# A two-block float32 forward pass: the MLP norm factor moved behind the product, operands split tile by tile, x fetched first

## What was changed

At the start x is fetched before the columns, the chunks and the constants; the ones come from a memset; the chunk splits and the small sigmoid stand behind the first norm on ScalarE. For the MLP, `hhi` and `hlo` are made of x times gain alone, tile by tile beside the output product, and the norm factor `r` is applied to the inner tiles after relu, before the square; relu moves to VectorE and the square to ScalarE. The mixed tiles are split beside the third gated projection. `group_unit` ends tile by tile in its last two input tiles. The second products of both feed-forwards wait for two inner tiles at a time and use the two halves of the eight banks in turn; their results are taken column by column. In the merge, the branch product stands before the fourth gate. The square root's table is loaded by an instruction of its own, at the head of `root`. The diff, cut to its core:

```diff
     C = {n: consts[:, i, :] for i, n in enumerate(CONSTS)}
-    ident, ones = C["ident"], C["ones"]
+    ident, ones = C["ident"], place("ones", 207.25, [P, P])
     epsc = small[:, 255:256]
...
     def group_unit(q, names, hi, lo, ready, cols=S):
...
         e, held = q.e, [begin(*name) for name in names]
-        order = [(k, i) for k in range(2) for i in range(3)] + [(0, 3), (1, 3)] + [(k, i) for k in range(2, KT) for i in range(4)]
+        order = [(k, i) for k in range(2) for i in range(3)] + [(0, 3), (1, 3)] + [(k, i) for k in range(2, KT - 2) for i in range(4)]
+        order += [(k, i) for i in range(4) for k in range(KT - 2, KT)]
         for k, i in order:
...
         def add(self, q, k):
-            q.wait_ge(*got["consts"].at("in"))
+            q.wait_ge(*set_dve.at("ones"))
             q.wait_ge(*norm_act.at(self.name, "sq", k))
...
         def root(self, q):
+            q.e.preload_act_table(ACT.Sqrt)
             q.wait_ge(*set_dve.at("eps"))
...
     def setup_dve(q):
...
         q.wait_ge(*set_act.at("sigmoid"))
...
     def start_act(q):
-        split_high(q, LEAD)
-        setup_act(q)
-        split_high(q)
         for k in range(KT):
...
         norm_mix.root(q)
+        split_high(q, LEAD)
         for k in range(KT):
             norm_mix.high(q, k, hhi)
+            if k == 0:
+                split_high(q)
+        setup_act(q)
         split_high(q, 3)
...
-    def gated_act(q, name, gate_raw, bias_at, sigs):
+    def gated_act(q, name, gate_raw, bias_at, sigs, beside=None):
         for u in range(KT):
...
             split_high(q)
-
...
+            if beside and u:
+                beside(q, u - 1)
+
+    def gated_dve(q, name, sigs, to, beside=None):
         for u in range(KT):
...
                 q.e.tensor_tensor(resid[:, u, :], resid[:, u, :], to[:], ALU.add).then_inc(*gate_dve.up(name, "add", u))
+                if beside and u:
+                    beside(q, u - 1)
...
+    def mix_high(q, k):
+        q.wait_ge(*gate_dve.at("x_proj", "add", k))
+        q.e.activation(mixhi[:, k, :], resid[:, k, :], ACT.Copy).then_inc(*mix_act.up("hi", k))
+
+    def mix_low(q, k):
+        q.wait_ge(*mix_act.at("hi", k))
+        q.e.tensor_tensor(mixlo[:, k, :], resid[:, k, :], mixhi[:, k, :].bitcast(F32), ALU.subtract).then_inc(*mix_dve.up("lo", k))
+
     def out_act(q):
         split_high(q)
-        for k in range(KT):
-            q.wait_ge(*gate_dve.at("x_proj", "add", KT - 1))
-            q.wait_ge(*used.at("x_proj", KT - 1))
-            q.e.activation(mixhi[:, k, :], resid[:, k, :], ACT.Copy).then_inc(*mix_act.up("hi", k))
+        mix_high(q, KT - 1)
         split_high(q, 3)
...
             q.wait_ge(*mix_dve.at("x", i))
+            q.e.activation(hhi[:, i, :], resid[:, i, :], ACT.Copy, scale=col("g_mlp", i)).then_inc(*norm_act.up("mlp", "hi", i))
             norm_mlp.square(q, i)
...
-        for k in range(KT):
-            q.wait_ge(*used.at("w_out", KT - 1))
-            norm_mlp.high(q, k, hhi)
-            if k == 0:
-                split_high(q)
-            elif k == 1:
-                q.wait_ge(*used.at("ctxk", 0))
-                q.e.activation(kctx[:, 0, :], bank[0][:, 0:M], ACT.Copy).then_inc(*ctx_act.up("k", 0))
-                take(ctx_act, "ctxk", 0)
-            elif k == 2:
-                split_high(q)
-            elif k == 3:
-                q.wait_ge(*used.at("ctxk", 1))
-                q.e.activation(kctx[:, 1, :], bank[1][:, 0:M], ACT.Copy).then_inc(*ctx_act.up("k", 1))
-                take(ctx_act, "ctxk", 1)
-                split_high(q)
-            elif k == 4:
-                split_high(q)
-            elif k == 5:
-                q.wait_ge(*used.at("ctxv", 1))
-                for tt in range(MT):
-                    q.e.activation(vctx[:, tt, :], bank[2 + tt][:, 0:MIX], ACT.Copy).then_inc(*ctx_act.up("v", tt))
-                    take(ctx_act, "ctxv", "rows", tt)
+        split_high(q)
+        for b in range(2):
+            q.wait_ge(*used.at("ctxk", b))
+            q.e.activation(kctx[:, b, :], bank[b][:, 0:M], ACT.Copy).then_inc(*ctx_act.up("k", b))
+            take(ctx_act, "ctxk", b)
+            split_high(q)
+        split_high(q)
+        q.wait_ge(*used.at("ctxv", 1))
+        for tt in range(MT):
+            q.e.activation(vctx[:, tt, :], bank[2 + tt][:, 0:MIX], ACT.Copy).then_inc(*ctx_act.up("v", tt))
+            take(ctx_act, "ctxv", "rows", tt)
...
     def out_dve_program(q):
         e = q.e
-        for k in range(KT):
-            q.wait_ge(*mix_act.at("hi", k))
-            e.tensor_tensor(mixlo[:, k, :], resid[:, k, :], mixhi[:, k, :].bitcast(F32), ALU.subtract).then_inc(*mix_dve.up("lo", k))
+        mix_low(q, KT - 1)
         q.wait_ge(*mod_dve.at("added", 23))
...
             take(mix_dve, "w_out", i)
+            q.wait_ge(*norm_act.at("mlp", "hi", i))
+            e.scalar_tensor_tensor(hlo[:, i, :], resid[:, i, :], col("g_mlp", i), hhi[:, i, :].bitcast(F32), ALU.mult,
+                                   ALU.subtract).then_inc(*norm_dve.up("mlp", "lo", i))
             if i == 2:
...
         norm_mlp.invert(q)
-        norm_mlp.tiles_dve(q, hhi, hlo, lambda k: col("g_mlp", k))
...
-    norm_tokens = Norm("tokens", resid, S, 182, bufs=4)
-
-    def down_unit(q, name, n, nk, hi, lo):
+    norm_tokens = Norm("tokens", resid, S, 182, bufs=4, sums=3)
+
+    def down_unit(q, name, n, nk, b0, hi, lo):
...
         for o in range(4):
+            b = b0 + o
             if n == 0:
-                q.wait_ge(*emptied(o))
-                fill(o, *name[:-1], "down", o)
+                q.wait_ge(*emptied(b))
+                fill(b, *name[:-1], "down", o)
             for kk in range(2):
                 k, w = 2 * n + kk, slice((kk * 4 + o) * P, (kk * 4 + o + 1) * P)
-                e.matmul(bank[o][:], wh[:, w], hi[:, k, :], start=(k == 0), stop=False)
-                e.matmul(bank[o][:], wh[:, w], lo[:, k, :], start=False, stop=False)
-                i = e.matmul(bank[o][:], wl[:, w], hi[:, k, :], start=False, stop=(k == nk - 1))
+                e.matmul(bank[b][:], wh[:, w], hi[:, k, :], start=(k == 0), stop=False)
+                e.matmul(bank[b][:], wh[:, w], lo[:, k, :], start=False, stop=False)
+                i = e.matmul(bank[b][:], wl[:, w], hi[:, k, :], start=False, stop=(k == nk - 1))
+            if 2 * n + 2 == nk:
+                if o < 3:
+                    i.then_inc(*col_made.up(*name[:-1], o))
         i.then_inc(*used.up(*name))
+
+    def column_made(o, *name):
+        return col_made.at(*name[:-1], o) if o < 3 else used.at(*name)
+
+    def ff1_bank(i):
+        return 4 * (i // HALF) + slot_bank("ff1", i)
+
+    def ff2_bank(half, g):
+        return 4 * ((half + g + 1) % 2)
...
     def mlp_pe(q):
...
             for name in up[4:] if half == 0 else up:
-                tile_unit(q, name, slot_bank(*name), hhi, hlo)
-            q.wait_ge(*u_dve.at("lo", HALF * half + HALF - 1))
+                tile_unit(q, name, ff1_bank(name[1]), hhi, hlo)
             for g in range(2):
                 for n in range(HALF // 2):
-                    down_unit(q, ("ff2", half, g, n), n, HALF, uhi, ulo)
+                    q.wait_ge(*u_dve.at("lo", HALF * half + 2 * n + 1))
+                    down_unit(q, ("ff2", half, g, n), n, HALF, ff2_bank(half, g), uhi, ulo)
                     if half and g and n == 1:
...
                     split_high(q)
-                q.wait_ge(*used.at("ff1", i))
+                q.wait_ge(*u_dve.at("relu", i))
                 if i >= 2:
-                    q.wait_ge(*u_dve.at("square", i - 2))
-                e.activation(fr[p][:], bank[slot_bank("ff1", i)][:], ACT.Relu).then_inc(*u_act.up("relu", i))
-                take(u_act, "ff1", i)
-                q.wait_ge(*u_dve.at("square", i))
+                    q.wait_ge(*u_dve.at("lo", i - 2))
+                e.activation(ft[p][:], fr[p][:], ACT.Square).then_inc(*u_act.up("square", i))
                 if half:
                     q.wait_ge(*used.at("ff2", half - 1, 1, HALF // 2 - 1))
+                q.wait_ge(*u_act.at("square", i))
                 e.activation(uhi[:, u, :], ft[p][:], ACT.Copy).then_inc(*u_act.up("hi", i))
...
                 i, p = HALF * half + u, u % 2
-                q.wait_ge(*u_act.at("relu", i))
+                q.wait_ge(*norm_dve.at("mlp", "r"))
+                q.wait_ge(*used.at("ff1", i))
                 if i >= 2:
-                    q.wait_ge(*u_dve.at("lo", i - 2))
-                e.tensor_tensor(ft[p][:], fr[p][:], fr[p][:], ALU.mult).then_inc(*u_dve.up("square", i))
+                    q.wait_ge(*u_act.at("square", i - 2))
+                e.scalar_tensor_tensor(fr[p][:], bank[ff1_bank(i)][:], 0.0, norm_mlp.r[:], ALU.max, ALU.mult).then_inc(*u_dve.up("relu", i))
+                take(u_dve, "ff1", i)
                 q.wait_ge(*u_act.at("hi", i))
...
                     k = 4 * g + o
-                    q.wait_ge(*used.at("ff2", half, g, HALF // 2 - 1))
```

(54 more changed lines are left out.)

## The computation

```python
# x (512 x 1024, float32) goes through a first block, then a second; all weights float32, D = 1024
h = rmsnorm(x, g_mix)                                # rmsnorm: x * rsqrt(mean(x * x) + 1e-6) * g
z = h @ w_in                                         # q, k, v of three mixers, and the gates
y_sb, y_ml, y_x = stick_breaking(z), mlstm(z), cross_attention(z, rmsnorm(mem, g_mem) @ w_mem_kv)
gates = sigmoid(z_gate + b_gate)                     # three of 512 x 1024
mixed = gates[0] * (y_sb @ w_sb_proj) + gates[1] * (y_ml @ w_ml_proj) + gates[2] * (y_x @ w_x_proj)
x = x + mixed @ w_out
u = rmsnorm(x, g_mlp) @ w_ff1                        # 512 x 4096
x = x + square(relu(u)) @ w_ff2

h = ada_norm(x, norm1_g, shift1, scale1)             # rmsnorm * (1 + scale) + shift, from c @ w_mod
proj = h @ w_in_2                                    # inputs of four mixers, and four gates
y = pool, fourier, hyena, neighbourhood_attention(proj, context keys and values from rmsnorm(ctx))
merged = sum(sigmoid(proj_gate[b]) * (y[b] @ w_branch[b]) for b in range(4))
x = x + g1 * (merged @ w_out_2)
up, g = split(ada_norm(x, norm2_g, shift2, scale2) @ ffn_w_up)      # 2 of 512 x 2816
x = x + g2 * ((silu(depthwise_conv(g)) * up) @ ffn_w_down)
out = rmsnorm(x, final_norm_g)
```

## Where the time went without the edit

| | |
|---|---|
| time, median of 3 runs | 2487.76 us (2486.35 to 2492.6) |
| profiled execution: its own time, and its span | 2489.4 us, 2487.6 us |
| busy in the span | PE 2271.2 us (91%), PEld 73%, GpSimd 40%, ScalarE 36%, VectorE 33% |
| mean granted clock of TensorE, share of full speed | 0.964 |
| chain that ended last, by engine | PE 82%, DVE 11%, ACT 5%, issue 1%, DMA 1% |
| start: first high parts of weights on ScalarE begin | 13.41, 14.70, 15.97 us (the first waits for its chunk) |
| start: issue on the queue | constants 0.73, columns 1.18, four parts of x from 1.65, chunks from 3.71 us |
| PE idle until VectorE had emptied banks of ff2 (L1219) | 2.1 us (L239) and 1.8 us (L1157); L1937: 0.9 us |
| PE idle until the last tile of the second feed-forward (L2021) | 2.2 us |
| PE idle in the tokens and final norms, for a square | 1.4 and 1.5 us |
| PE idle for the first tile after the tokens and ffn norms (L332) | 6.5 and 6.6 us |
| MATMUL of L256 on `hhi`, 1020 to 1135 us, mean | 424 ns (389 ns is the median of all of L256) |
| last norm: table load, then root | load starts at 2473.12 us, root at 2474.92 us, 0.52 us idle between them |

### One profiled run, no edit

One profiled execution on the slowest core, in us unless ns is written; L12 is line 12 of the kernel. 1 busy time (PEld: TensorE's weight loads), 2 busy tenths in 40 slices (PEclk: granted clock), 3 DMA queues, 4 the chain that ended last, 5 costly groups with the idle time before them and its releaser, 6 DMA issues.

```text
span 2487.6 us, 24420 instructions
## 1 busy us (share of the span) xinstructions
PE 2271.2 (91%) x10216; PEld 1821.3 (73%) x10216; DVE 809.9 (33%) x1115; ACT 883.9 (36%) x1285; POOL 990.1 (40%) x412
## 2 busy tenths in 40 slices
PE   5999999989789899889999987987799998999997
PEld 3887778777577777668778765865588876788776
DVE  2002322392430342346012026455622113633201
ACT  3335653344433444334124222333333213433221
POOL 1534344443544644334434422431334423444441
PEclk9999999999889999999999998998999999999999
DMA  3323233232324433323223221231222322333321
GB/s 116 113 82 94 93 101 93 86 93 77 102 77 143 133 98 108 119 68 114 89 88 99 93 80 64 77 117 49 60 93 88 107 68 68 102 94 95 100 93 43
DMA packets 61988, 228.75 MB, mean 92 GB/s; under 512 B 6997, under 2 KB 7381, under 8 KB 61367
## 3 DMA queue, kind: packets, MB, share of 16 engines
q1 hardware_dynamic: 61878, 227.19, 29.2%
HBM read 225.06 MB, written 2.10 MB: 91 GB/s over the span
## 4 chain that ended last, share of the span: by engine, by line
PE 82%; DVE 11%; ACT 5%; issue 1%; DMA 1%; POOL 0%; SPq 0%; DVEq 0%; ACTq 0%
PE bank L239 14%; PE bank L241 14%; PE bank L240 14%; PE bank L1157 4%; PE bank L1158 4%; PE bank L1159 4%; DVE ml_acc L685 2%; PE bank L256 2%; PE bank L257 2%; PE bank L258 2%; PE bank L297 2%; PE bank L274 2%; PE bank L276 2%; PE bank L275 2%; PE bank L478 1%; ACT whi L213 1%
## 5 line engine op out<-in xcount | busy, mean ns | idle before, releaser
L219 POOL TENSOR_TENSOR wlo<-raw,whi 128x1024 fp32r<-128x1024 f32 x408 | 989.9, 2435 | 1461.2 <-ACT whi L213 1461.1
L213 ACT ACTIVATE whi<-raw 128x1024 fp32r<-128x1024 f32 x408 | 424.6, 1052 | 522.3 <-PE bank L1159 218.2
L239 PE MATMUL bank<-hhi,whi 128*128 128x512 f32 x1440 | 570.1, 396 | 11.5 <-POOL wlo L219 4.9
L240 PE MATMUL bank<-hlo,whi 128*128 128x512 f32 x1440 | 564.0, 392 | 0.0
L241 PE MATMUL bank<-hhi,wlo 128*128 128x512 f32 x1440 | 563.6, 391 | 0.0
L239 PEld LDWEIGHTS bank<-hhi,whi 128*128 128x128 f32 x1440 | 272.8, 189 | 73.2 <-issue 11.2
L241 PEld LDWEIGHTS bank<-hhi,wlo 128*128 128x128 f32 x1440 | 272.5, 189 | 57.5
L240 PEld LDWEIGHTS bank<-hlo,whi 128*128 128x128 f32 x1440 | 272.7, 189 | 57.2 <-issue 1.5
L1157 PE MATMUL bank<-ff_uhi,whi 128*128 128x512 f32 x256 | 101.7, 397 | 7.4 <-DVE ff_ulo L1214 5.6
L1158 PE MATMUL bank<-ff_ulo,whi 128*128 128x512 f32 x256 | 100.7, 393 | 0.0
L1159 PE MATMUL bank<-ff_uhi,wlo 128*128 128x512 f32 x256 | 100.6, 393 | 0.0
(11 more groups left out here) (461 smaller groups left out, 3624.1 us busy)
## 6 DMA issues: line engine op xcount, KB each, us to landing
raw<-in_stream_dram SPq DMA_DIRECT2D x408, 512.0 KB, 3.6
x<-in_xT_dram SPq DMA_DIRECT2D x4, 512.0 KB, 7.9
resid<-in_xT_dram SPq DMA_DIRECT2D x1, 2048.0 KB, 7.6
out_dram<-result SPq DMA_DIRECT2D x4, 512.0 KB, 2.7
na_bias<-in_rpb_dram SPq DMA_DIRECT2D x1, 1792.0 KB, 7.6
x_mem<-in_memT_dram SPq DMA_DIRECT2D x1, 1024.0 KB, 5.1
ctx<-in_ctxT_dram SPq DMA_DIRECT2D x1, 1024.0 KB, 9.7
consts<-in_consts_dram SPq DMA_DIRECT2D x1, 704.0 KB, 4.3
```

The lines of the kernel that those rows point to most:

```text
L213: q.e.activation(whi[c % SLOTS][:], raw[c % SLOTS][:], ACT.Copy).then_inc(*hi_made.up(*NAMES[c]))
L219: q.e.tensor_tensor(wlo[c % SLOTS][:], raw[c % SLOTS][:], whi[c % SLOTS][:].bitcast(F32), ALU.subtract).then_inc(*lo_made.up(*NAMES[c]))
L239: e.matmul(out, wh[:, w], hi[:, k, 0:cols], start=(k == 0), stop=False)
L240: e.matmul(out, wh[:, w], lo[:, k, 0:cols], start=False, stop=False)
```

## Measured

New time over old: 0.975, so faster.

The changed kernel takes 2426.2 us (median of four runs, 2425.49 to 2426.8) against 2487.53 us before, a ratio of 0.975 with a 95% interval of 0.9733 to 0.9766. That is 61.3 us faster.

What follows compares the result with a forecast made beforehand. TensorE, busy 91% of the span, was taken to bound the kernel. Removed waits of 49 us plus about 3 us from the clock, less 2 us for extra tile work, gave 50 us, so 2438 us, range 2427 to 2453.

Steps and rivals of the forecast that it cites:

- the term for the clock: Groups behind an idle stretch run at 424 ns a matmul where 389 is usual; fewer stalls give about 3 us more.
- The idle term: TensorE's waits at stage boundaries: removed ones sum to 49 us, less 2 us that extra tile work on ACT may cost.
- the start: Before the first product: first square 14 us sooner, 1 to 2 us back as a new wait, net 13 us.
- the context eviction: TensorE's wait for it falls from 7.1 us to about 1, as nothing stands before it on ACT; 6 us.
- the low parts behind the groups: TensorE's wait for low parts behind three groups goes, 4.9 us.
- the extra tile work on ScalarE: Beside the output product, more tile work on ACT may cost TensorE 2 us.
- the rival: Follow-ups at four boundaries: restoring a pause costs idle time only, 7.8, 4.3, 5.1 and 5.5 us slower; no chance given.
- Inner tiles: The wait for inner tiles goes, as the second product begins with tiles 0 and 1; 5.6 us.
- The fourth low part in the merge: Its wait in the merge goes, as its slot no longer waits for the last merged tile; 5.1 us.
- The mixed tile: TensorE's wait for the mixed tile goes, 4.3 us.
- The explicit table load: Before the root, the table load already stands ahead of its wait, so preloading it explicitly brings nothing.
- The way to the other side: Whole kernel: fewer pauses lower the mean granted clock from 0.964 to 0.94, TensorE work grows 58 us, about 2496 us.

## Review

### Why the prediction was right in direction and too small in size

**Main cause.** The kernel became 61.3 us faster because TensorE, which has work for over 90% of the span, lost many short waits at stage boundaries, and because each such wait had cost more than its own length. The profiled span fell by 64.1 us (2487.6 to 2423.5): idle time of TensorE went from 216.4 to 167.2 us, 49.2 us less, and its busy time from 2271.2 to 2256.3 us for the same instructions, 14.9 us less, as matmuls that had run at half clock behind the pauses now ran at full clock.

**The step that failed: the term for the clock.** The prediction summed 49 us of waits, took off 2 us for new ones, and added "about 3 us" because matmuls behind an idle stretch average 424 ns where 389 is usual. The clock term was mis-sized: 14.9 us of busy time went. The mean of 424 ns had been taken for a small excess at one boundary. But that group's average mixes a few matmuls at half clock with many at full clock, and the length of a single pipelined matmul (0.63 us for 0.39) understates what a step costs: one starts every 427 ns for every 227 ns. Counted by stretches, the granted clock stood at 0.50 to 0.54 for 3.5 to 6.3 us behind six of the removed pauses, 29.4 us in all, of which 47%, about 13.8 us, is loss. With 14.9 us in place of 3 the same sum gives 62 us.

**The idle term: right in its sum, partly by luck.** Of idle time the sum had 49 - 2 = 47 us, and 49.2 us went. But the waits that the prediction named brought only about 44 us: the start 10.1 us for 13, the context eviction 5.5 for 6, the low parts behind the groups 3.4 for 4.9, the others what was said. The 2 us that the extra tile work on ScalarE might cost are not seen; the wait for the squares of the MLP norm grew from 0.6 to 1.2 us. About 5 us came net from waits that it had not named, as one for the keys of the cross-attention (2.6 us to 0), one in the second block's filters (9.0 to 7.3 us) and those for squares of the norm before the second feed-forward (2.2 to 1.0 us).

**Shown by putting single parts back.** With every second product waiting for its last inner tile again, the kernel took 2439.33 us, 13.1 us slower, for 7.9 us of idle time; half-clock stretches of 6.3 and 3.7 us were back. With the mixed tiles split only after the projection it took 2433.52 us, 7.3 us slower for 4.3 us idle; with the branch product behind the last gate 2433.89 us, 7.7 us slower for 5.1 us idle; in both, the stretch behind the pause was back at a granted clock of 0.50. With the MLP norm in front of the product 2433.4 us, 7.2 us slower for 5.6 us more idle at that boundary. The four together put back waits of 22.9 us and cost 35.3 us. So the rival, that a pause costs its idle time alone, falls for the four as a whole. In the profiled executions their spans grew by 35.8 us, of which 23.6 us are idle and 12.2 us busy time. It does not fall for each: with the inner tiles' and the branch product's edit busy time grew by 6.2 and 3.7 us, but with the mixed tiles' only by 1.5 us and with the MLP norm's by 0.8 us. There the half-clock stretch came back behind the pause, and half-clock stretches elsewhere in the kernel went away, so half-clock time does in part move. The Trainium skill, page "TensorE: Matmul & The Clock Gate", section "HAM oscillation — how this bites in real kernels", describes a kernel in which each wait for data is followed by matmuls at the lower clock; these traces agree for six pauses, with 13 matmuls in 5.6 us behind one of them and 26 without it, but not for every pause, as told below.

**The start: right mechanism, one term mis-sized.** A net gain of 13 us was forecast: x 14 us sooner, less 1 to 2 us as a wait for low parts of weights, which now start after the root of the first norm. The root did begin sooner, at 14.75 us for 30.93, by 16.2 us. But the first product began at 27.22 us for 37.31, only 10.1 us sooner, and with the old start put back the kernel took 2435.03 us, 8.8 us slower. The 6 us between were not a wait for low parts. GpSimd's four subtractions, which used to be over before VectorE began its tiles, now ran beside them, and VectorE's operations with two tensors in SBUF took 2.7 to 2.8 us each for 0.69 to 0.75 us. With GpSimd's four subtractions cut to 32 columns the same operations took 0.7 us each, the first product began at 21.73 us, and the kernel took 2419.66 us, 6.5 us faster than the changed one. The reciprocal, with one tensor input, took 3.35 us in both. The Trainium skill, page "SBUF — State Buffer", section "Who interferes with whom", says that a VectorE instruction with two inputs in SBUF contends with a GpSimd instruction that reads SBUF, and that one with at most one such input does not; the trace agrees, as each delayed operation took about as long as one GpSimd subtraction (10.16 / 4 = 2.5 us), and the reciprocal was not delayed.

**The other boundaries, by the waits.** The context eviction: 7.1 us before, 1.6 after (forecast about 1). Inner tiles: 5.6 to 0. The fourth low part in the merge: 5.1 to 0. The mixed tile: 4.3 to 0. Bank waits of the second products, 4.8 us in all, and the last tile of the second feed-forward, 2.2 us: both gone. The low parts behind the four-tile groups fell short: 4.9 to 1.5, where 0 was forecast. About 3 us were forecast at the norm of the tokens and the final one, and their waits for squares, of 1.4 and 1.5 us, are gone.

**The explicit table load.** Loading the square root's table by an instruction of its own was forecast to bring nothing. In the first norm the load stands right behind the last square in both traces (at 29.64 us before, at 13.46 us afterwards, 1.28 us long each time), while the last sum still runs. No run took it out alone, so this rests on the traces.

**The way to the other side.** The strongest case against the change was that the mean granted clock would fall from 0.964 to 0.94 with fewer pauses and the kernel would take 2496 us. It did not occur: the clock rose to 0.967, with the six stretches at half clock gone.

**What stays open.** The five parts that were put back alone, the start among them, sum to 44.1 us. The other 17 us (the two halves of the banks, the end of the four-tile groups, results taken column by column) were read from the traces and not run alone. Why a half-clock stretch follows one pause and not another was not settled: in the kernel before, the first of two pauses of 2.8 us before the MLP's second products was followed by one and the second was not; with both pauses put back, the second was followed by a half-clock stretch of 3.7 us too. One execution of each kernel was profiled, so how far the stretches change between executions of one kernel is not shown.

### What to carry to other kernels

Price a pause of TensorE by its idle time and the half-clock stretch behind it: look at the granted clock of the few microseconds after each wait, not at the mean length of a group, and count steps from start to start. Here putting back a pause of 4 to 5 us cost about 7.5 us. Then compare busy time over the whole span, as stretches elsewhere can come and go with the same edit. When work is moved ahead or behind, check what then runs at the same time: VectorE operations with two tensor inputs took nearly four times as long beside GpSimd subtractions, and that took 6 us of a 16 us gain.

### What the runs showed of the hardware that was not expected

- Short pauses can be followed by long stretches at half clock: 2.8 us of idle time before the MLP's second product were followed by 6.3 us at a granted clock of 0.52, which lose 3.0 us, more than the pause itself. The 7.1 us pause before the first MLP product was followed by 5.1 us.
- The length of such a stretch varies from kernel to kernel at the same place: 5.1 us and 3.8 us behind 7.1 and 7.2 us of idle time.
- Beside VectorE, GpSimd's four subtractions took 10.16 us, where the kernel before needed 9.26 us for the same four, 0.9 us more, while VectorE's three operations took 8.3 us for 2.1. VectorE bore most of the delay; no run shows why.
